# State-space rounds: other PSUM banks for the channel tiles, and a new order of Pool's products and of the prompt states

### What does this kernel compute?

```python
z, xbc, dt_raw, q, k, v, f_raw, gate_s, gate_a = jnp.split(rmsnorm(h, norm1_g) @ w_in, splits, axis=-1)
xbc = silu(causal_dwconv(xpad, conv_w, conv_b))          # 4 taps
xs, bm, cm = jnp.split(xbc, [D_INNER, D_INNER + SSD_GROUPS * D_STATE], axis=-1)
...
# ssd_chunked: prompt as chunks of 16, 128, 128; samples as 8 chunks of 8 with their own h0
seg = acum[:, :, :, None] - acum[:, :, None, :]
lmat = jnp.exp(jnp.where(mask, seg, -jnp.inf))
cb = jnp.einsum('bcign,bcjgn->bcijg', Cc, Bc)
y_diag = jnp.einsum('bcijgr,bcjgrp->bcigrp', cb[..., None] * lmat * dtc[:, :, None], xc)
states = jnp.einsum('bcjgn,bcjgr,bcjgrp->bcgrpn', Bc, decay_to_end * dtc, xc)
h = dec * h + st                                          # over the chunks
y_off = jnp.einsum('bcign,bcigr,bcgrpn->bcigrp', Cc, jnp.exp(acum), h_starts)
y = grouped_rmsnorm((y_diag + y_off + d_skip * xs) * silu(z), ssd_norm_g)
```

### Which lines change?

Four things move. The channel tiles go to banks 7, 0, 1, 2 in place of 0, 1, 2, 3, and TensorE waits for the sums of the sample state ahead of the second and the fourth tile in place of the first and the third; the outer products go to banks 0, 1, 2, 4, and the turned outputs to banks 6 and 3. Pool makes all three products by the decay to the end first, then those by dt, then those by the skip weight, each kind with its own semaphore. The states of the first two prompt chunks are made between the second and the third turn of the sample states, and the third behind the fourth turn. The outer products signal in pairs (hs_ps counts two for each round), the wait on hf_ev is gone, and one on y_raw stands ahead of them. In the diff the declarations of the semaphores are left out.

```diff
--- before.py
+++ after.py
...
         pool_passed = S["pool_passed"]
         zero_ok = sem("zero_ok")
         ssm_in = A["state_ssm"].rearrange("a s h p n -> (a s) (h p) n")
@@ -421,6 +422,9 @@
         ssm_p = A["ssm_p"].rearrange("a b h p n -> (a b h p) n")
         le = [S["tri_le"], S["tri_le"], S["tri_le2"]]
         gt = [S["tri_gt"], S["tri_gt"], S["tri_gt2"]]
+        chan = [ps[i] for i in (7, 0, 1, 2)]
+        hs = [ps[i] for i in (0, 1, 2, 4)]
+        yt = [ps[6], ps[3]]
         block = ctx.enter_context(nc.Block())
 
         def tile_of(g, m):
@@ -504,15 +508,18 @@
                 pool.drain()
                 pool.tensor_copy(diag8(cx), xs2[:, 3, 0:64].rearrange("n (s j) -> n s j", j=8))
                 pool.tensor_copy(cx[:, 8, 64:80], xs2[:, 3, 64:80]).then_inc(compact, 1)
+                def by_head(dst, t, r, by):
+                    return pool.tensor_tensor(dst[0:r, t, :].rearrange("k (h p) -> k h p", h=4),
+                                              tok[0:r, t, 0:256].rearrange("k (h p) -> k h p", h=4),
+                                              bc(by.unsqueeze(2), [r, 4, HP]), ALU.mult)
+
                 for t, r in enumerate(ROWS):
                     pool.wait_ge(tok_ev, 3 * g + t + 1)
-                    x4 = tok[0:r, t, 0:256].rearrange("k (h p) -> k h p", h=4)
-                    for dst, by in ((xdt, S["dt"][0:r, t, bass.ds(4 * g, 4)]),
-                                    (xw, S["w_end"][0:r, t, bass.ds(4 * g, 4)]),
-                                    (dx, S["dskip"][0:r, bass.ds(4 * g, 4)])):
-                        i = pool.tensor_tensor(dst[0:r, t, :].rearrange("k (h p) -> k h p", h=4), x4,
-                                               bc(by.unsqueeze(2), [r, 4, HP]), ALU.mult)
-                    i.then_inc(x_ok, 1)
+                    by_head(xw, t, r, S["w_end"][0:r, t, bass.ds(4 * g, 4)]).then_inc(xw_ok, 1)
+                for t, r in enumerate(ROWS):
+                    by_head(xdt, t, r, S["dt"][0:r, t, bass.ds(4 * g, 4)]).then_inc(xdt_ok, 1)
+                for t, r in enumerate(ROWS):
+                    by_head(dx, t, r, S["dskip"][0:r, bass.ds(4 * g, 4)]).then_inc(dx_ok, 1)
                 pool.tensor_tensor(bm[:, :, :], bc(tok[0:64, 2, 256:384].unsqueeze(1), [NS, NSEQ, N]),
                                    bc(S["seg8"][:, :].unsqueeze(2), [NS, NSEQ, N]), ALU.mult).then_inc(b_ok, 1)
                 for t, r in enumerate(ROWS):
@@ -531,10 +538,10 @@
 
                 for m in range(4):
                     act.wait_ge(f_ps, 4 * g + m + 1)
-                    act.activation(xp[:, m, 3:259], ps[m][:, 0:256], ACT.Copy)
-                    act.activation(xp[:, m, 259:275], ps[m][:, 320:336], ACT.Copy)
+                    act.activation(xp[:, m, 3:259], chan[m][:, 0:256], ACT.Copy)
+                    act.activation(xp[:, m, 259:275], chan[m][:, 320:336], ACT.Copy)
                     act.activation(xp[:, m, 275:363].rearrange("p (s w) -> p s w", w=11)[:, :, 3:11],
-                                   ps[m][:, 256:320].rearrange("p (s j) -> p s j", j=8), ACT.Copy).then_inc(f_ev, 1)
+                                   chan[m][:, 256:320].rearrange("p (s j) -> p s j", j=8), ACT.Copy).then_inc(f_ev, 1)
                     act.drain()
                     act.wait_ge(f_pad, 4 * g + m + 1)
                     o = tile_of(g, m)
@@ -569,7 +576,7 @@
             def y_out(g):
                 for h in range(2):
                     act.wait_ge(yt_ps, 2 * g + h + 1)
-                    act.activation(S["yT"][:, bass.ds(2 * g + h, 1), :], ps[6 + h][:, 0:T].unsqueeze(1), ACT.Identity,
+                    act.activation(S["yT"][:, bass.ds(2 * g + h, 1), :], yt[h][:, 0:T].unsqueeze(1), ACT.Identity,
                                    scale=S["gcol"][:, bass.ds(2 * g + h, 1)]).then_inc(yt_ev, 1)
 
             channels_out(0)
@@ -634,6 +641,7 @@
                         v.drain()
 
                 for t, r in enumerate(ROWS):
+                    v.wait_ge(dx_ok, 3 * g + t + 1)
                     v.wait_ge(y_ps, 3 * g + t + 1)
                     if t == 0:
                         v.tensor_tensor(y[0:r, t, :], ps[4 + t][0:r, 0:256], dx[0:r, t, :], ALU.add)
@@ -652,22 +660,22 @@
                 v.wait_ge(h0_in, 32 * g + 32)
                 v.wait_ge(states_sent, 48 * g + 48)
                 v.wait_ge(hf_ps, g + 1)
-                v.tensor_copy(hpo[:, :, :], ps[3][:, 256:512].rearrange("p (a n) -> p a n", a=2)).then_inc(hf_ev, 1)
+                v.tensor_copy(hpo[:, :, :], ps[3][:, 256:512].rearrange("p (a n) -> p a n", a=2))
                 for a in range(2):
                     v.tensor_tensor(hso[:, a, :, :], h0[:, a, :, :],
                                     bc(S["dec_s"][:, bass.ds(2 * g + a, 1), :].rearrange("p o s -> p (o s)")
                                        .unsqueeze(2), [P, NSEQ, N]), ALU.mult)
                     v.drain()
+                    v.wait_ge(hs_ps, 2 * g + a + 1)
                     for b in range(2):
-                        v.wait_ge(hs_ps, 4 * g + 2 * a + b + 1)
                         i = v.tensor_tensor(hso[:, a, 4 * b:4 * b + 4, :], hso[:, a, 4 * b:4 * b + 4, :],
-                                            ps[(2 * a + b)][:, :].rearrange("p (s n) -> p s n", n=N), ALU.add)
+                                            hs[2 * a + b][:, :].rearrange("p (s n) -> p s n", n=N), ALU.add)
                     i.then_inc(hs_ev, 1)
                 for t, r in enumerate(ROWS):
                     v.wait_ge(y_rs, 3 * g + t + 1)
                     v.tensor_scalar(y[0:r, t, :], y[0:r, t, :], yss[0:r, t:t + 1], None, ALU.mult).then_inc(y_n, 1)
             v.wait_ge(cv_ps, 1)
-            v.tensor_copy(cvo[:, 0:4, :], ps[4][:, :].rearrange("p (a n) -> p a n", n=P)).then_inc(cv_ev, 1)
+            v.tensor_copy(cvo[:, 0:4, :], ps[7][:, :].rearrange("p (a n) -> p a n", n=P)).then_inc(cv_ev, 1)
             v.tensor_copy(cvo[:, 4:6, :], ps[5][:, 0:256].rearrange("p (a n) -> p a n", n=P))
             v.tensor_copy(cvo[0:96, 6, :], ps[5][0:96, 256:384]).then_inc(cv_ev, 1)
 
@@ -679,10 +687,10 @@
 
                 pe.wait_ge(wf_in, 48 * g + 48)
                 for m in range(4):
-                    if m % 2 == 0:
+                    if m % 2:
                         pe.wait_ge(hs_ev, 2 * g + m // 2 + 1)
                     for k in range(KT):
-                        mm = pe.matmul(ps[m][:, 0:T], wg[:, k, P * m:P * m + P], S["xnT"][:, k, :],
+                        mm = pe.matmul(chan[m][:, 0:T], wg[:, k, P * m:P * m + P], S["xnT"][:, k, :],
                                        start=(k == 0), stop=(k == KT - 1))
                     mm.then_inc(f_ps, 1)
 
@@ -717,6 +725,12 @@
                               r4[0:r, t, :].rearrange("k (h i) -> k h i", h=4)[:, :, 0:r],
                               start=True, stop=True).then_inc(seg_ps, 1)
 
+                def state(t, r):
+                    k0 = 64 if t == 2 else 0
+                    o = ps[7][:, 256 * t:256 * t + 256] if t < 2 else ps[3][:, 0:256]
+                    pe.wait_ge(xw_ok, 3 * g + t + 1)
+                    pe.matmul(o, tok[k0:r, t, 256:384], xw[k0:r, t, :], start=True, stop=True).then_inc(st_ps, 1)
+
                 pe.wait_ge(h0_in, 32 * g + 32)
                 for b in range(4):
                     if b:
@@ -726,16 +740,15 @@
                             o = 256 * (s % 2) + P * a
                             mm = pe.transpose(ps[(b + 3) % 4][:, o:o + P], h0[:, a, s, :], idn[:, :])
                     mm.then_inc(ht_ps, 1)
-
-                pe.wait_ge(cbm_ok, 3 * g + 3)
+                    if b == 1:
+                        pe.wait_ge(cbm_ok, 3 * g + 3)
+                        state(0, ROWS[0])
+                        state(1, ROWS[1])
                 pe.wait_ge(ht_ev, 4 * g + 1)
+                state(2, ROWS[2])
+
                 for t, r in enumerate(ROWS):
-                    pe.wait_ge(x_ok, 3 * g + t + 1)
-                    k0 = 64 if t == 2 else 0
-                    o = ps[7][:, 256 * t:256 * t + 256] if t < 2 else ps[3][:, 0:256]
-                    pe.matmul(o, tok[k0:r, t, 256:384], xw[k0:r, t, :], start=True, stop=True).then_inc(st_ps, 1)
-
-                for t, r in enumerate(ROWS):
+                    pe.wait_ge(xdt_ok, 3 * g + t + 1)
                     pe.wait_ge(m_ok, 3 * g + t + 1)
                     for h in range(4):
                         mm = pe.matmul(ps[4 + t][0:r, HP * h:HP * h + HP], e4[0:r, t, P * h:P * h + r],
@@ -760,20 +773,19 @@
                     mm = pe.transpose(ps[3][:, 256 + P * a:256 + P * a + P], hp[:, 2, P * a:P * a + P], idn[:, :])
                 mm.then_inc(hf_ps, 1)
                 pe.wait_ge(b_ok, g + 1)
+                pe.wait_ge(y_raw, 3 * g + 1)
                 for a in range(2):
                     for b in range(2):
-                        if 2 * a + b == 3:
-                            pe.wait_ge(hf_ev, g + 1)
-
```

(18 more changed lines are left out.)

### What did one profiled run look like?

One profiled execution on the slowest core, in us unless ns is written; L12 is line 12 of the kernel. 1 busy time (PEld: TensorE's weight loads), 2 busy tenths in 40 slices (PEclk: granted clock), 3 DMA queues, 4 the chain that ended last, 5 costly groups with the idle time before them and its releaser, 6 DMA issues. The chain is left out here.

```text
span 1401.2 us, 24371 instructions
## 1 busy us (share of the span) xinstructions
PE 1177.1 (84%) x8763; PEld 747.3 (53%) x8763; DVE 621.2 (44%) x1359; ACT 237.9 (17%) x657; POOL 205.8 (15%) x416
## 2 busy tenths in 40 slices
PE   5799999999999699787799999988976777567674
PEld 3675676676666455555566666554533433334342
DVE  2246645655654566433300000147754645445444
ACT  1122332232232144322100000110000000000001
POOL 3024423432432412111010000000000000000001
PEclk9799999999999899899999999989987879878887
DMA  7043352344332221435394647449999999999993
GB/s 211 21 106 94 90 153 66 112 129 121 96 90 64 70 60 37 130 114 177 105 301 108 137 107 282 180 158 422 425 425 426 426 425 426 426 426 426 426 427 138
DMA packets 163358, 300.00 MB, mean 214 GB/s; under 512 B 19650, under 2 KB 147106, under 8 KB 150994
## 3 DMA queue, kind: packets, MB, share of 16 engines
q1 hardware_dynamic: 160402, 294.52, 58.7%
q0 software_dynamic: 1264, 3.84, 1.1%
q10 hardware_dynamic: 1616, 0.55, 0.2%
HBM read 286.98 MB, written 11.90 MB: 213 GB/s over the span
## 5 line engine op out<-in xcount | busy, mean ns | idle before, releaser
L685 PE MATMUL psg<-stretch 128*128 128x336 f32 x512 | 159.7, 477 | 11.3 <-DVE h_sample_out L663 9.6
L685 PEld LDWEIGHTS psg<-stretch 128*128 128x128 f32 x512 | 103.6, 204 | 69.1 <-DVE h_sample_out L663 15.4
L1764 DVE TENSOR_TENSOR xtok<-xtok,psb 128x1024 f32<-128x1024 f32 (+1 forms) x99 | 117.7, 1217 | 25.0 <-PE psb L2046 25.0
L2021 PE MATMUL psb<-w_out_sb,stretch 128*32 128x256 f32 x640 | 56.6, 527 | 54.5 <-issue 32.6
L600 DVE SCALAR_TENSOR_TENSOR x_conv<-x_padded,conv_wh,x_conv 128x360 f32<-128x360 f32 x96 | 57.0, 593 | 94.5 <-ACT x_conv L541 83.6
L2046 PE MATMUL psb<-stretch,yT 32*128 32x256 f32 (+1 forms) x792 | 61.0, 407 | 30.0 <-DVE xtok L1764 27.9
L694 PE MATMUL psg<-stretch 128*128 128x256 f32 (+1 forms) x384 | 84.5, 380 | 0.0
L1613 DVE SCALAR_TENSOR_TENSOR w_merge<-w_merge,psb 128x336 f32<-128x336 f32 x16 | 7.3, 499 | 171.3 <-PE psb L1933 171.3
L1755 DVE SCALAR_TENSOR_TENSOR stretch<-stretch,psb 128x128 f32<-128x128 f32 x33 | 9.5, 286 | 165.1 <-ACT stretch L1586 165.1
L694 PEld LDWEIGHTS psg<-stretch 128*128 128x128 f32 (+1 forms) x384 | 67.3, 177 | 14.5
L2021 PE MATMUL psb<-w_merge,stretch 128*32 128x256 f32 x768 | 56.4, 459 | 21.8 <-DMA w_merge<-in_w_exp_up 21.8
(11 more groups left out here) (481 smaller groups left out, 1927.1 us busy)
## 6 DMA issues: line engine op xcount, KB each, us to landing
w_gate_up<-in_w_exp_gate SPq DMA_DIRECT2D x11, 2048.0 KB, 31.4
w_gate_up<-in_w_exp_up SPq DMA_DIRECT2D x11, 2048.0 KB, 36.1
w_down<-in_w_exp_down SPq DMA_DIRECT2D x11, 2048.0 KB, 37.3
w_merge<-in_w_exp_gate SPq DMA_DIRECT2D x11, 2048.0 KB, 32.1
w_merge<-in_w_exp_up SPq DMA_DIRECT2D x11, 2048.0 KB, 37.8
w_merge<-in_w_exp_down SPq DMA_DIRECT2D x11, 2048.0 KB, 39.2
stretch<-in_w_exp_down SPq DMA_DIRECT2D x10, 2048.0 KB, 33.5
w_out_sb<-in_w_exp_gate SPq DMA_DIRECT2D x10, 2048.0 KB, 27.4
```

The costliest lines, as they stand in the source:

```text
L685: mm = pe.matmul(ps[m][:, 0:T], wg[:, k, P * m:P * m + P], S["xnT"][:, k, :], start=(k == 0), stop=(k == KT - 1))
L1764: return v.tensor_tensor(x, x, sc[0:r, :, c:c + 256], ALU.add)
L2021: mm = pe.matmul(ph[h][32 * j:32 * j + 32, :], xg[x][:, k, :], w_gu[w][:, :, k, P * j:P * j + P], start=(k == 0), stop=(k == KT - 1))
```

### How long did it take before?

| | |
|---|---|
| time, median of 3 runs | 1406.28 us (1403.79 to 1407.74) |
| the profiled execution's own time, its span | 1403.12 us, 1401.2 us |
| TensorE matmul busy | 1177.1 us (84%) |
| VectorE busy | 621.2 us (44%) |
| ScalarE, Pool busy | 237.9 us (17%), 205.8 us (15%) |
| the rounds | from 75.8 us to about 476 us of the span |
| mean granted TensorE clock | 0.914 |
| DMA over the span, and from 1020 us on | 214 GB/s, 401 GB/s |

### Did it help?

Faster: a run takes 2.8% less time than it did.

The changed kernel takes 1365.3 us (median of 6 runs, 1363.19 to 1369.97) against 1405.66 us for the kernel before (6 runs, 1403.79 to 1407.74): ratio 0.9721, 95% interval 0.9700 to 0.9742. That is some 40 us, twice the fall that was forecast. The profiled execution took 1364.43 us with a span of 1362.7 us, at a mean granted clock of 0.920.

A forecast was written before the change was run, and what follows sets the result against it. TensorE was taken to set the pace in the eight state-space rounds; removing three waits (7.3 + 1.3 + 9.6 = 18.2 us) gives 1406.3 - 18.2 = 1388.1 us, and 3 us of clock leads to 1385 us, 8 in 10 between 1374 and 1394.

The forecast's parts named there:

- wait of the third state for Pool's products: In the eight state-space rounds, TensorE's wait for Pool's third product goes: 7.3 us over eight rounds.
- wait of the last outer product for the copy of the prompt state: In each round, TensorE's wait for VectorE's copy goes, the last outer product moving to bank 4: 1.3 us.
- wait of the channel products for the sums: Ahead of the next round's channel products, TensorE's wait for VectorE's sums of the sample state goes: 9.6 us over seven.
- clock in the seven channel stretches: A denser turn over may keep the clock up at the channel stretches: 12.0 us, of which a quarter, 3 us, counted.
- pairing the signals costs nothing: At the outer products, signals in pairs cost nothing, since VectorE is at its decay product until then.
- Carried over whole: What follows the rounds waits for them, so the 18.2 us saved there comes off the whole kernel time.
- The feared other side: Two more low-clock stretches in each round, about 2 us each, cost 32 us: 1420 us; unlikely, slower at 0.03.

### Why the direction was right and the size wrong

The main cause of the gain: TensorE no longer stands still for VectorE at the end of each round, and so its clock no longer falls at the start of the next one. With only VectorE's sums of the sample state waited for again ahead of the first and the third channel tile, and all else of the change kept, the kernel took 1405.45 us (ratio to the kernel before 0.998, 0.9961 to 1.0): practically nothing of the 40 us was left. TensorE then paused 3.67 us in each of seven rounds, 25.7 us, and the channel products behind the pauses took 16 us more. When that same pause was filled with products whose result is thrown away, every later round's stretch of channel products (the channel stretch) went back to 18.35 us, its time without a low clock, and the kernel took 1396.73 us, although the useful products started just as late: the low clock there was the pause's doing. The pause of 1.37 us in the kernel before was itself never filled, so that it alone brought the low clock there is argued from these runs and not shown.

The rounds themselves shrank by 45.8 us in the traces, from the first channel product to the end of the last outer product (393.1 to 347.3 us). Against the terms of the forecast:

| term | forecast | in the traces |
|---|---|---|
| wait of the third state for Pool's products | 7.3 us | 8 x 0.98 = 7.8 us |
| wait of the last outer product for the copy of the prompt state | 1.3 us | 8 x 1.27 = 10.2 us |
| wait of the channel products for the sums | 9.6 us | 9.6 us |
| clock in the seven channel stretches | 3 us (a quarter of 12.0) | 141.4 - 128.5 = 12.9 us |
| clock in the output products | not seen | 3 x 1.6 = 4.8 us |
| sum | 21 us | 45.3 us |

So the forecast was short in three terms: the clock of the channel stretches by 9.9 us, the wait for the copy by 8.9 us, and 4.8 us that it did not have.

- **The clock was mis-sized.** The forecast saw the low clock at the start of the channel stretch, priced its full return at 12.0 us and then counted a quarter of it. All of it came back: seven stretches went from 141.4 us to 128.5 us, and the granted clock over their first 4 us from 0.50 to 0.63 up to 1.00. The forecast counted the pause as sure to go and the clock as a chance of a quarter; in the runs the one went with the other. The Trainium skill, "TensorE: Matmul & The Clock Gate", section "Part 1: The HAM clock gate", says that the default state is throttled and that activity releases the throttle. Two runs agree: in the second turn over of each the granted clock was 1.00 behind the filled pause and 0.50 behind the bare pause of 3.67 us.
- **A second low-clock stretch was missed.** In three of the eight rounds before, the products from the decay matrix to the outputs of the samples took 6.43 us in place of 4.84 us. This window of the kernel before shows one of them (PEclk is the third figure from the end):

```profile
211.59:218.02 6.43, 6.43 (x45) 4.45 (x44) 4.32 (x9) 1.02 (x4) 2.77 (x5) 0.73 0.00 0
```

  In the changed kernel the same work takes 4.83 to 4.84 us in all eight rounds. It does so too with only Pool's new order and the moved states on the kernel before, where the pauses at the end of the turn over stayed, and in the changed kernel with Pool's order and the states put back, where the 0.91 us pause right ahead of these products returned. So neither the 0.91 us pause nor the later ones brought this stretch by themselves; why it came in three rounds of eight stays open.
- **The wait of 0.16 us was priced by its idle time.** It was the last outer product's wait for VectorE's copy of the prompt state, and it stood between the two outer products of a pair, which read different 32-partition slices and run side by side when nothing separates them. Eight instructions in a row take 1.99 us; with the wait, six took 1.98 us and the last two came alone. It cost 0.16 us of idle time and 1.11 us of lost overlap. The copy ended only at 319.77 us in round six, and the last product started at 319.83 us; most of its wait is hidden under the third product:

```profile
319.36 0.41 DVE L655 COPY h_prompt_out<-psg 128x256 f32<-128x256 f32 x1
```

  With that wait put back alone in the changed kernel (last product to bank 3, behind the copy) the kernel took 1391.74 us, and five of seven channel stretches began at the lower clock again. The Trainium skill, same page, section "Part 3: Packing small matmuls", says that matmuls in different row tiles of the array run concurrently; the 1.99 us for eight against 1.98 us for six agree.
- **Pool's wait was right as a size and wrong as a term of its own.** On the kernel before alone, the new order of Pool's products and states brought a ratio of 0.998 (0.9962 to 0.9998): the 0.91 us pause vanished and the wait for the copy grew from 0.16 to 1.11 us. Only once the banks take VectorE out of TensorE's way do the 7.8 us stay in the rounds, and even there the two kernels' times can't be told apart (ratios to before 0.971 without those two moves, 0.9721 with them). The forecast took all three waits away at once, so its sum holds, but it listed them as three separate gains; with VectorE's chain behind them they hand the time on to one another. The three come to 0.98 + 1.27 + 1.37 = 3.62 us a round before, and with only the wait for the sums put back they come back as the one pause of 3.67 us.
- **The wait for the sums went as forecast.** With the first tile in bank 7, which no sum reads, VectorE has the time: the first pair of sums ends 3.7 us into the channel stretch, the second tile comes 4.6 us into it. That pairing the signals costs nothing was right as well, and it brings nothing that shows: with a signal for each product the four again took 1.99 us, and the kernel 1363.75 us.
- **"Carried over whole" was nearly right.** Of the 45.8 us by which the rounds shrank the span kept 38.5 us. Part of the rest shows behind the last round, where VectorE's work isn't shortened. TensorE's timeline before, then after (the output turns wait for VectorE, then attention's first query products):

```profile
473.09 1.48 PE L776 MATMUL psg<-ident,y_rows 128*128 128x128 f32 x6 [3.22 <-DVE y_rows L668]
480.37 6.30 PE L1127 MATMUL psa<-stretch,w_q 128*128 128x336 f32 x16 [5.79 <-PEq L379]
```

```profile
431.49 1.48 PE L788 MATMUL psg<-ident,y_rows 128*128 128x128 f32 x6 [4.75 <-DVE y_rows L676]
438.80 7.76 PE L1139 MATMUL psa<-stretch,w_q 128*128 128x336 f32 x16 [5.83 <-PEq L379]
```

  From the end of the last outer product to the first query product it is 11.4 us before and 13.8 us after, and those first products take 1.5 us longer. Another 1.9 us is the later start of the first channel product (77.67 against 75.82 us), which differs from run to run (76.00 us in the run with Pool's order put back). The last 1.5 us or so are not traced.

The feared other side, more low-clock stretches once the pauses are gone (priced at 1420 us), did not come: the granted clock over all eight rounds of the changed kernel is 1.00.

### What carries over to other kernels?

When the engine that sets the pace shows several short pauses in a row, ask which one of them is set by another engine's chain: taking away the others only lengthens that one, and taking that one away can free all of them. Give the first work behind such a wait a buffer that the slow engine doesn't hold, so that the wait moves a tile later. Price a wait on TensorE with what follows it, the granted clock of the next stretch and the overlap of the products it separates, and not with its idle time alone.

### What did the runs show of the hardware that was not expected?

- A pause of 1.1 to 1.4 us of TensorE near the end of the turn over (the passage from one round to the next) was followed by a stretch at the lower clock in most rounds (all seven in the kernel before, with 1.37 us right ahead of the stretch; five of seven with 1.11 us ahead of the last outer product, in the changed kernel with only that product's wait for the copy put back), at a cost of 1.5 to 3.0 us each, more than the pause itself. A pause of 0.91 us some 7 us ahead of the stretch, the only one in the turn over, was followed by none in seven rounds.
- The length of the pause does not settle it. Ahead of the first round TensorE pauses 1.56 to 1.71 us; in four traces (the kernels before and after among them) the first 4 us behind that pause ran at 1.00 and the stretch took 18.32 us, in three they ran at 0.50 and it took 21.3 to 21.4 us. In those three the clock had been at 0.50 over the 6 us before already, in the four at 0.62 to 0.66.
- A wait that showed 0.16 us of idle time kept apart two products on different slices of 32 partitions, which otherwise run side by side: 3.26 us for four products in place of 1.99 us.
